# Feed-forward gate, up and convolution chunks with the weights stationary and the tokens moving

## The diff under test

The 22 gate and up chunks and the six convolution chunks take the form of `chunk_fm`, with 256 tokens moving. The weights of these chunks are loaded as blocks of 256 columns. The transposes of `u` and of the hidden activations are gone; VectorE scales the products by row tiles `rsb` (made by one matmul of ones with a diagonal, once for each of the two norms), and takes over the copies that ScalarE made of the products. The gate's sigmoid reads a scaled copy in SBUF in place of PSUM.

```diff
 load, FFN (convolution chunks: load_halves, likewise)
-                load_cols(Q_FFN + 2 * j, a["w_ffn_gate_2"][0], bass.ds(j * W, W))
-                load_cols(Q_FFN + 1 + 2 * j, a["w_ffn_up_2"][0], bass.ds(j * W, W))
+                for i, w in enumerate((a["w_ffn_gate_2"][0], a["w_ffn_up_2"][0])):
+                    for s in range(4):
+                        sp.wait_ge(split_lo, 8 * (Q_FFN + i + 2 * j) + 2 * s - 6)
+                        sp.dma_start(raw[:, s, :, :].rearrange("p k (e n) -> p (k e) n", e=2),
+                                     tile_rows(w, (s // 2) * BW, BW, bass.ds(j * W + (s % 2) * T, T))
+                                     ).then_inc(raw_in[s], 16)
 TensorE
+            def chunk_ff(q, banks, new=None, step=None):
+                for h in range(8):
+                    ...
+                    pe.wait_ge(split_lo, 8 * q + h + 1)
+                    for e in range(4):
+                        k = 8 * (h // 4) + 4 * (h % 2) + e
+                        for x in range(2):
+                            dst = ps[banks[2 * (h // 2 % 2) + x]][:, 0:T]
+                            cols = slice((e % 2) * T + x * P, (e % 2) * T + (x + 1) * P)
+                            w_h, w_l = w_hi[:, h % 4, e // 2, cols], w_lo[:, h % 4, e // 2, cols]
+                            pe.matmul(dst, w_h, h_hi[:, k, META:TM], start=(k == 0), stop=False)
+                            pe.matmul(dst, w_h, h_lo[:, k, META:TM], start=False, stop=False)
+                            ins = pe.matmul(dst, w_l, h_hi[:, k, META:TM], start=False, stop=(k == KT - 1))
+                    ins.then_inc(half_done, 1)
+            def chunk_u(n, step):      # the same on x1t, half 0 of the columns and then half 1
+                    ...
-            def turn_hid(n, first, banks=(6, 7)):
-                ...
-                for k in range(4):
-                    for b in range(NT):
-                        c = (k % 2) * T + b * P
-                        ins = pe.transpose(ps[banks[k // 2]][:, c:c + P], hact[:, b, k * P:(k + 1) * P], ident[:, :])
-                        for x in range(2):     # hyena_step: 12 times
-                            for b in range(NT):
-                                ins = pe.transpose(ps[7][:, x * T + b * P:x * T + (b + 1) * P], u[:, m % 2, b, c:c + P],
-                                                   ident[:, :])
+                if g == ROW2_AT + 2:
+                    pe.matmul(ps[2][:, 0:T], onesm[:, :], dgm[:, :], start=True, stop=True).then_inc(rsb_prod, 1)
 VectorE
+            def scale_gate(n):
+                dve.wait_ge(half_done, 8 * (Q_FFN + 2 * n) + 8)
+                for x in range(4):
+                    ins = dve.tensor_tensor(gact[:, x, :], ps[FF_BANKS[0][x]][:, 0:T], rsb[:, 0:T], ALU.mult)
+                ins.then_inc(g_kept, 1)
             def gate_product(n):
                 dve.wait_ge(g_sig, n + 1)
-                for b in range(NT):
-                    ins = dve.scalar_tensor_tensor(gact[:, b, :], ps[b][:, :], rx[:, b:b + 1], gact[:, b, :],
-                                                   ALU.mult, ALU.mult)
-                ins.then_inc(g_kept, 1)
+                dve.tensor_tensor(gact[:, :, :], gact[:, :, :], hact[:, :, :], ALU.mult).then_inc(g_prod, 1)
+                dve.wait_ge(g_prod, 2 * n + 1)
+                dve.tensor_tensor(gact[:, :, :], gact[:, :, :], rsb[:, 0:T].unsqueeze(1).broadcast_to([P, 4, T]),
+                                  ALU.mult).then_inc(g_prod, 1)
 up_product
-                for b in range(NT):
-                    ins = dve.scalar_tensor_tensor(hact[:, b, :], ps[2 + b][:, :], rx[:, b:b + 1], gact[:, b, :], ...)
+                for x in range(4):
+                    ins = dve.tensor_tensor(hid[:, bass.ds(n * 4 + x, 1), :].rearrange("p k t -> p (k t)"),
+                                            ps[FF_BANKS[1][x]][:, 0:T], gact[:, x, :], ALU.mult)
 ScalarE
-                    ins = act.activation(gact[:, b, :], ps[b][:, :], ACT.Sigmoid, scale=rx[:, b:b + 1])
+                act.activation(hact[:, :, :], gact[:, :, :], ACT.Sigmoid).then_inc(g_sig, 1)
-            def keep_hid(n, banks=(6, 7)):
-                ...
```

More of the change, by code:

```diff
@@ L220, in hybrid_layers @@
         sq2 = at("sq2", [P, W], F32, h_at + 16 * KB)
-        u = at("u", [P, 2, NT, W], F32, d0 + 32 * KB)
+        u = at("u", [P, 2, 2, T], F32, d0 + 32 * KB)
+        dgm = at("dgm", [P, T], F32, d0 + 46 * KB)
+        onesm = at("onesm", [P, P], F32, d0 + 47 * KB)
         ukv = at("ukv", [P, NT, W], F32, d0 + 40 * KB)
@@ L238, in hybrid_layers @@
         st_lo = at("st_lo", [P, 2, 4, T], F32R, d0 + 52 * KB)
-        gact = at("gact", [P, NT, W], F32, d0 + 60 * KB)
-        hact = at("hact", [P, NT, W], F32, d0 + 64 * KB)
+        gact = at("gact", [P, 4, T], F32, d0 + 60 * KB)
+        hact = at("hact", [P, 4, T], F32, d0 + 64 * KB)
+        dg2 = at("dg2", [P, T], F32, d0 + 68 * KB)
+        onesq2 = at("onesq2", [P, P], F32, d0 + 70 * KB)
         zf = at("zf", [P, 3, 3, P], F32, x1_at)
@@ L397, in hybrid_layers @@
         g_kept = sem("g_kept")
+        g_prod = sem("g_prod")
         hid_ready = sem("hid_ready")
@@ L453, in hybrid_layers @@
         KEEP = 10
-        HID_LAST = (3, 7)
+        FF_BANKS = ((0, 1, 4, 5), (2, 3, 6, 7))
         LB_AT = 12
@@ L511, in hybrid_layers @@
         ATT2_BANK = [2, 5, 6]
-        U_AT = [8 * (3 + v // 2) + KEEP + 1 + 3 * (v % 2) for v in range(12)]
-        Z_AT = U_AT[7] + 3
+        U_AT = [8 * (3 + v // 2) + 4 * (v % 2) + 3 + FM_KEEP for v in range(12)]
+        ROW2_AT = 8
+        Z_AT = U_AT[7] + 7
         ZT_AT = Z_AT + 3
@@ L526, in hybrid_layers @@
             [(O2 - 16, 3), (O2 - 15, 4), (O2 - 13, 3), (O2 - 12, 4), (O2 - 5, 3), (O2 - 5, 4), (O2 + 3, 3), (O2 + 3, 4)],
-            [(O2 + 11, 6), (O2 + 12, 7), (O2 + 19, 6), (O2 + 20, 7), (O2 + 27, 6), (O2 + 28, 7), (FF + 3, 6), (FF + 3, 7)],
+            [(O2 + 11, 6), (O2 + 12, 7), (O2 + 19, 6), (O2 + 20, 7), (O2 + 27, 6), (O2 + 28, 7), (FF + 1, 2), (FF + 1, 7)],
         ]
@@ L623, in _ @@
             for n in range(N_U):
+                if n >= 3:
+                    load_halves(Q_PROJ2 + n, a["w_in_2"][0], CHUNKS2[n])
+                    continue
                 load_cols(Q_PROJ2 + n, a["w_in_2"][0], slice(CHUNKS2[n], CHUNKS2[n] + W))
@@ L1111, in keep_u @@
                 for b in range(NT):
-                    dst = uq[:, n, b, :] if n < 2 else ukv[:, b, :] if n == 2 else u[:, (n - 3) % 2, b, :]
+                    dst = uq[:, n, b, :] if n < 2 else ukv[:, b, :]
                     ins = act.activation(dst, ps[3 * (n % 2) + b][:, :], ACT.Copy, scale=rx[:, b:b + 1])
@@ L1171, in hyena_step @@
                         if v == 0:
-                            act.wait_ge(qk_kept, 3)
+                            act.wait_ge(qk_kept, 2)
+                        if v == 4:
+                            act.wait_ge(rot_ready, 6)
+                        if v == 8:
+                            act.wait_ge(o_prod, base_i + 8)
                         for x in range(2):
                             i = 4 * U_ORDER[v // 2] + 2 * (v % 2) + x
-                            ins = act.activation(ut[:, i, :], ps[7][:, x * T:(x + 1) * T], ACT.Identity,
+                            ins = act.activation(ut[:, i, :], u[:, v % 2, x, :], ACT.Identity,
                                                  scale=vec_b[:, 24 + i:25 + i], bias=vec_a[:, 72 + i:73 + i])
@@ L1195, in _ @@
                         act.wait_ge(rs_ready, n_roots[0])
-                    if h == 2 and 0 < n <= N_U:
+                    if h == 2 and 0 < n <= 3:
                         keep_u(n - 1)
@@ L1212, in sigmoid_gate @@
             def sigmoid_gate(n):
-                act.wait_ge(half_done, 8 * (Q_FFN + 2 * n) + 8)
-                for b in range(NT):
-                    ins = act.activation(gact[:, b, :], ps[b][:, :], ACT.Sigmoid, scale=rx[:, b:b + 1])
-                ins.then_inc(g_sig, 1)
-            def keep_hid(n, banks=(6, 7)):
[L1219 to L1223, removed]
+                act.wait_ge(g_kept, n + 1)
+                act.activation(hact[:, :, :], gact[:, :, :], ACT.Sigmoid).then_inc(g_sig, 1)
             def ffn(n, first, last=False):
@@ L1232, in ffn @@
                     split_half(Q_FFN + 1 + 2 * n, h)
[L1233 to L1240, removed]
+                    if h == (6 if first else 4):
                         sigmoid_gate(n)
@@ L1258, in _ @@
                 if h == 2:
-                    keep_hid(D_FF // W - 1, HID_LAST)
-                    act.wait_ge(hid_kept, D_FF // W)
+                    act.wait_ge(hid_ready, D_FF // W)
             with act.Fori(0, (FKT // 4 - 3) // 2) as i:
@@ L1913, in hyena_step @@
             def hyena_step(g):
-                for v, e in enumerate(U_AT):
+                if g == ROW2_AT:
+                    dve.memset(onesm[:, :], 1.0)
+                    for b in range(NT):
```

(158 more changed lines are left out.)

## The program it belongs to

```python
h = rms_norm_2(x, mix_norm_g)
proj = h @ w_in                                   # 2048 x 8704 weights
u_h, q, k, v, g = jnp.split(proj, [c0, c1, c2, c3], axis=-1)   # u_h: 3072 columns
u_h = centred_short_conv(u_h, hy_conv_w, hy_conv_b)            # 3 taps along the tokens
x0, x1, hv = jnp.split(u_h, 3, axis=-1)
...
x = x + merged @ w_out
h2 = rms_norm_2(x, ffn_norm_g)
return x + (jax.nn.silu(h2 @ w_ffn_gate) * (h2 @ w_ffn_up)) @ w_ffn_down   # D_FF = 5632
```

## Baseline

| what | value |
|---|---|
| median of the runs | 2256.63 us |
| profiled execution: time, span | 2255.29 us, 2253.6 us |
| PE busy | 2232.4 us (99% of the span), 10652 matmuls |
| PE weight loads busy | 1825.0 us (81%) |
| DVE, ACT, POOL busy | 1338.2 us (59%), 1006.9 us (45%), 365.2 us (16%) |
| chain that ended last | PE 92%, DVE 5%, ACT 2%, issue 1% |
| mean granted TensorE clock | 0.998 |
| DMA | 398.97 MB, mean 177 GB/s |

### Profiler output for the unedited kernel

One profiled execution on the slowest core, in us unless ns is written; L12 is line 12 of the kernel. 1 busy time (PEld: TensorE's weight loads), 2 busy tenths in 40 slices (PEclk: granted clock), 3 DMA queues, 4 the chain that ended last, 5 costly groups with the idle time before them and its releaser, 6 DMA issues.

```text
span 2253.6 us, 27755 instructions
## 1 busy us (share of the span) xinstructions
PE 2232.4 (99%) x10652; PEld 1825.0 (81%) x10652; DVE 1338.2 (59%) x1727; ACT 1006.9 (45%) x1339; POOL 365.2 (16%) x457
## 2 busy tenths in 40 slices
PE   9999999999999999999999999999999999999999
PEld 7788889988878777788777888888888888888887
DVE  5878557968575565666565555555554455445454
ACT  6446544253444435555433344445444444444443
POOL 3878787830000000000000000000000000000000
PEclk9999999999999999999999999999999999999999
DMA  8555656444466634544535564555555555555553
GB/s 271 178 160 177 190 163 180 140 152 155 145 197 225 213 132 153 182 152 149 175 113 180 193 206 171 193 168 187 189 186 187 184 186 186 186 187 187 186 186 131
DMA packets 196224, 398.97 MB, mean 177 GB/s; under 512 B 9703, under 2 KB 35570, under 8 KB 190608
## 3 DMA queue, kind: packets, MB, share of 16 engines
q1 hardware_dynamic: 191216, 386.56, 51.8%
q0 software_dynamic: 2848, 7.66, 1.3%
q10 hardware_dynamic: 2064, 3.42, 0.5%
HBM read 395.51 MB, written 2.10 MB: 176 GB/s over the span
## 4 chain that ended last, share of the span: by engine, by line
PE 92%; DVE 5%; ACT 2%; issue 1%; ACTq 0%; DVEq 0%
PE ps L2089 26%; PE ps L2091 26%; PE ps L2090 26%; PE ps L2172 2%; PE ps L2173 2%; PE ps L2174 2%; DVE w_lo L1288 2%; PE ps L2358 1%; PE ps L2120 1%; PE ps L2656 1%; PE ps L2642 1%; PE ps L2514 1%; ACT sqj L869 1%; ACT w_hi L761 0%; PE ps L2702 0%
## 5 line engine op out<-in xcount | busy, mean ns | idle before, releaser
L1288 DVE TENSOR_TENSOR w_lo<-raw,w_hi 128x1024 fp32r<-128x1024 f32 x720 | 896.1, 1254 | 686.1 <-ACT w_hi L761 681.7
L761 ACT ACTIVATE w_hi<-raw 128x1024 fp32r<-128x1024 f32 x720 | 751.2, 1058 | 679.9 <-PE ps L2091 627.2
L2089 PE MATMUL ps<-w_hi,h_hi 128*128 128x512 f32 x1408 | 567.6, 403 | 4.7 <-DVE w_lo L1288 4.5
L2091 PE MATMUL ps<-w_hi,h_lo 128*128 128x512 f32 x1408 | 555.6, 395 | 0.0
L2090 PE MATMUL ps<-w_lo,h_hi 128*128 128x512 f32 x1408 | 553.2, 393 | 0.0
L2089 PEld LDWEIGHTS ps<-w_hi,h_hi 128*128 128x128 f32 x1408 | 265.2, 188 | 69.1 <-issue 6.7
L2091 PEld LDWEIGHTS ps<-w_hi,h_lo 128*128 128x128 f32 x1408 | 264.5, 188 | 61.8
L2090 PEld LDWEIGHTS ps<-w_lo,h_hi 128*128 128x128 f32 x1408 | 265.1, 188 | 58.4 <-issue 1.4
L2089 PE MATMUL ps<-w_hi,x1t 128*128 128x512 f32 x672 | 272.9, 406 | 5.2 <-DVE w_lo L1288 5.2
L2090 PE MATMUL ps<-w_lo,x1t 128*128 128x512 f32 x672 | 266.7, 397 | 0.0
L2091 PE MATMUL ps<-w_hi,x1t 128*128 128x512 f32 x672 | 265.5, 395 | 0.0
(11 more groups left out here) (453 smaller groups left out, 2319.1 us busy)
## 6 DMA issues: line engine op xcount, KB each, us to landing
raw<-w_in SPq DMA_DIRECT2D x163, 1024.0 KB, 5.3
raw<-w_ffn_gate SPq DMA_DIRECT2D x44, 1024.0 KB, 5.2
raw<-w_ffn_up SPq DMA_DIRECT2D x44, 1024.0 KB, 5.1
raw<-w_ffn_down SPq DMA_DIRECT2D x44, 1024.0 KB, 4.8
raw<-w_out SPq DMA_DIRECT2D x32, 1024.0 KB, 5.1
raw<-w_branch SPq DMA_DIRECT2D x16, 1024.0 KB, 5.0
raw<-w_br_hyena SPq DMA_DIRECT2D x8, 1024.0 KB, 5.1
raw<-w_br_attn SPq DMA_DIRECT2D x8, 1024.0 KB, 5.0
```

The source lines that it names most:

```text
L761: act.activation(w_hi[:, h % 4, :, 0:width], raw[:, h // 2, 2 * (h % 2):2 * (h % 2) + 2, 0:width], ACT.Copy).then_inc(split_hi, 1)
L1288: dve.tensor_tensor(w_lo[:, h % 4, :, 0:width], raw[:, h // 2, 2 * (h % 2):2 * (h % 2) + 2, 0:width], w_hi[:, h % 4, :, 0:width].bitcast(F ...
L2089: pe.matmul(dst, hi, w_h, start=first, stop=False)
L2091: return pe.matmul(dst, lo, w_h, start=False, stop=last)
```

## Timing with the edit

Faster: a run takes 0.53% less time than it did.

| | us |
|---|---|
| before, median of four runs (2256.52 to 2258.68) | 2257.28 |
| after, median of four runs (2242.23 to 2247.17) | 2244.39 |
| ratio, with its 95% interval | 0.9947 (0.9935 to 0.9959) |
| after, profiled execution: time, span | 2247.17, 2245.5 |

A forecast was written before the change was run, and what follows sets the result against it. The prediction took TensorE to bound every stage touched: 2257 us, plus 12 for doubled matmuls, minus 15 for transposes, plus 2 for row matmuls and waits, gave 2256 us, with a range of 2247 to 2276 us.

The forecast's parts named there:

- TensorE is the bound: Every stage the change touches: TensorE, busy 99% of the span and 92% of the chain of waits, sets the end.
- Two matmuls of 256 columns cost 0.0045 us more than one of 512: In 28 chunks of 96 matmuls: a pair of 256 columns costs about 0.236 us, 0.0045 us more, adding 12 us.
- The line that gave 0.0045 us: Line through 0.1250 us at 272 columns and 0.2314 us at 512, giving 0.118 us for a matmul of 256.
- The transposes of the feed-forward are worth 0.88 us a group: Feed-forward: 11 groups of eight transposes cost 0.88 us each, 9.7 us in all, much of it the float32r/float32 switch.
- The convolution's transposes less its doubled matmuls give 2.7 us: Convolution chunks: 12 groups of four transposes, 5.3 us together, go, against the added cost of halving these chunks' matmuls.
- The estimate of 0.44 us for a group of four: Convolution: each of 12 groups of four transposes taken at half of a group of eight, 5.3 us together.
- Row tiles and waits cost about 2 us: Two added row matmuls with their switches, and some waits on VectorE making row tiles where the lead is thin: about 2 us.
- What ScalarE and VectorE do stays hidden behind the lead of the weight split: Work moving between ScalarE and VectorE, 45% and 59% busy, should stay hidden behind the split's lead.
- The way to slower: Matmul floor of 0.125 us: a pair takes 0.250 us, 28 chunks add 50 us, near 2294 us; slower by over 0.2%: 0.33.

## Review

### Why the prediction was wrong

The prediction was 2256 us, no change (range 2247 to 2276); measured were 2244.39 us, 0.53% under before. The main cause of the gain is two things of like size. The feed-forward's transposes cost 9.8 us, and giving them up is paid with only some 5 us for the doubled matmuls, so that with the feed-forward part alone the kernel took 2250.93 us, 4.7 us less than before. And in the convolution part a wait of VectorE on TensorE's transposes falls away, which had left TensorE without weights: with that part alone the kernel took 2250.03 us, 5.6 us less, of which 3.6 us or more lie in the one chunk behind the convolution, 2.7 us of them the wait. The two parts alone make 10.3 us; the whole change gave 12.9 us, with an interval of 9.3 to 14.7 us.

- **TensorE is the bound.** Right: it is busy 99% of the span in both kernels and makes 92% of the chain.
- **Two matmuls of 256 columns cost 0.0045 us more than one of 512, 12 us in all.** This term failed. In the feed-forward 196 steps of 256 columns take 0.1169 us each in the changed kernel, and before 125 steps of 512 took 0.2314 us each, so a pair costs 0.0024 us more; over 22 feed-forward chunks that is 5.1 us where 9.5 us were forecast. The line that gave 0.0045 us went through 512 columns with token tiles stationary and 272 columns with weights stationary, and was read as if only the columns differed. With pairs of 256 in the old form, tokens stationary, the kernel took 2266.28 us, 10.7 us more than before, 0.0054 us a pair: for the old form the forecast was even low. In the new form weight tiles are stationary, and that is the cheaper side: when the changed kernel's stationary tiles were read from the token rows, with the moving columns, the order and the PSUM places kept, its chunks rose from 22.45 to 22.88 us. So the swap of the operands pays back more than half of what the doubled number of matmuls costs. The Trainium skill, TensorE: Matmul & The Clock Gate, section Back-to-back issue gap, lists 262 cycles for 256 columns and 518 for 512, as the gap of single matmuls; by it a pair would cost 6 cycles or 0.0025 us more, which is an estimate of 6.7 us for 2688 pairs. The pair measured with weights stationary agrees with it (0.0024 us), the pair with tokens stationary doesn't (0.0054 us), and the paces themselves, 0.1169 and 0.2314 us, are longer than the 0.109 and 0.216 us that it gives.
- **The transposes of the feed-forward are worth 0.88 us a group, 9.7 us in all, and much of that is the switch between data types.** The price was right, its make-up was not. A gate and an up chunk with a group between them took 45.33 us, 0.9 us more than 192 steps of 0.2314 us, and the last group took 0.89 us, some 9.8 us together. But eight transposes that start 0.109 us apart fill 0.79 us of it; left to the switch is the first matmul behind them, which takes 0.32 us to the next one, 0.09 us more than usual.
- **The convolution's transposes less its doubled matmuls give 2.7 us.** Near: the six chunks went from 160.0 to 157.6 us, and the last eight transposes, in the chunk behind, are 0.9 us more, 3.3 us together. The estimate of 0.44 us for a group of four was right: they start 0.109 us apart too.
- **Row tiles and waits cost about 2 us.** Less than half: 0.4 us in the projection, and about 0.2 us in the first two feed-forward chunks, which grew by 0.6 us, the rest of it the dearer pairs.
- **What ScalarE and VectorE do stays hidden behind the lead of the weight split.** This failed for the kernel before, and it was the larger surprise. Behind the last convolution chunk VectorE waited 8.2 us for ScalarE, which waited for TensorE's transposes; then it had the taps and a spectrum step to do, and TensorE, out of weights, stood for 2.4 us, after which its granted clock was 0.50 for some 3 us in the profiled execution. The Trainium skill, TensorE: Matmul & The Clock Gate, section Architectural detail: the array is 16× 32×32, not 1× 128×128, says that ScalarE and VectorE take their instructions in strict order; the trace agrees, as VectorE split no weights until the taps and the spectrum step were done, 13.9 us after the last ones. With the taps read two halves later, and every transpose kept, the kernel took 2252.0 us, 3.6 us less than before, and the chunk fell from 34.33 us to 30.23 us (from 32.93 us, where the clock didn't fall). The change has no such round trip: VectorE scales `u` out of PSUM itself and reads it from SBUF. The wait stood in the waits of the kernel before; the prediction had looked only at the rate of matmuls and at averages of busy time, and 5% of the chain was VectorE.
- **The way to slower, 0.125 us as a floor for any matmul with its weight load, so that 256 columns cost as much as 272:** it did not happen; 256 columns took 0.1169 us.

Open is why a stationary tile from the token rows is dearer by 0.0022 us a matmul of 256 columns.

### What to carry to other kernels

When a change turns a product round, read the pace of each form from rows with the same stationary source, since the number of columns is not all that sets it. For each group of transposes that goes, look at who waits for its result: an engine that waits for TensorE and also feeds it can turn a few tenths of a microsecond into several, and moving the waiting step later may give back most of it without touching TensorE's work. A bound engine with 99% busy time still has waits worth finding, so list them for the stretch of the change before summing durations.

### What was not expected of the hardware

- Where the stationary tile comes from makes a difference to the pace of float32r matmuls: 0.1169 us for 256 columns with a weight tile, 0.1192 us with a token tile, with the same moving columns, order and PSUM places, though the values differ. Token rows are not the dearer source everywhere: with 512 columns moving a matmul took 0.2314 us with these rows stationary, and 0.2333 us (22.40 us by 96) in the down chunks, where the hidden activations are stationary and the products land in other PSUM banks.
- 272 columns take 0.1250 us and 256 take 0.1169 us, both with weights stationary: 0.0081 us for 16 columns, more than the 0.0071 us that 16 columns cost between 256 and 512 with tokens stationary (0.1185 and 0.2314 us). The two are in different stages, and which of their differences matters was not tried.
- A wait of 2.43 us in a stream of matmuls was followed by about 3 us at a granted clock of 0.50 in one execution; in three others the same wait was followed by a granted clock of 1.00, and the chunk was 1.4 us shorter.
